# Routing and scatter of a mixture of experts in two steps, with a table of block positions

**Trace summary.** One profiled execution on the slowest core, in us unless ns is written; L12 is line 12 of the kernel. 1 busy time (PEld: TensorE's weight loads), 2 busy tenths in 40 slices (PEclk: granted clock), 3 DMA queues, 4 the chain that ended last, 5 costly groups with the idle time before them and its releaser, 6 DMA issues. The chain is left out here.

```text
span 2272.9 us, 26253 instructions
## 1 busy us (share of the span) xinstructions
PE 1916.0 (84%) x9109; PEld 1503.6 (66%) x9110; DVE 1378.1 (61%) x1999; ACT 900.0 (40%) x1319; POOL 125.4 (6%) x180
## 2 busy tenths in 40 slices
PE   2999998995499999994777899897991799999980
PEld 2677797453388888883766676675551688888870
DVE  4787795335267877665446566663334565758775
ACT  4321123221256666553223343432111465647651
POOL 0000000000200000002210000000003000000005
PEclk9999998996699999997898899998995899999995
DMA  6687673003668888868200000004006576778877
GB/s 226 209 319 261 240 278 116 28 28 141 248 222 301 321 301 300 297 234 312 95 33 17 17 6 12 12 10 158 37 28 247 195 293 225 291 272 318 312 274 287
DMA packets 165900, 427.27 MB, mean 188 GB/s; under 512 B 15740, under 2 KB 33409, under 8 KB 165761
## 3 DMA queue, kind: packets, MB, share of 16 engines
q1 hardware_dynamic: 137116, 319.81, 38.8%
q10 hardware_dynamic: 15274, 54.63, 6.3%
q0 software_dynamic: 13440, 51.91, 6.3%
HBM read 347.10 MB, written 79.22 MB: 188 GB/s over the span
## 5 line engine op out<-in xcount | busy, mean ns | idle before, releaser
L1309 DVE TENSOR_TENSOR w_l<-raw,w_h 128x1024 fp32r<-128x1024 f32 x392 | 453.0, 1217 | 63.8 <-ACT w_h L799 63.6
L799 ACT ACTIVATE w_h<-raw 128x1024 fp32r<-128x1024 f32 x392 | 382.4, 1049 | 192.1 <-PE ps L1570 91.3
L1570 PE MATMUL ps<-w_h,rowsT_h 128*128 128x512 f32 x768 | 305.0, 397 | 4.7 <-DVE rowsT_l L1313 4.7
L1570 PE MATMUL ps<-w_h,rowsT_l 128*128 128x512 f32 x768 | 301.1, 392 | 0.0
L1570 PE MATMUL ps<-w_l,rowsT_h 128*128 128x512 f32 x768 | 300.6, 391 | 0.0
L1570 PE MATMUL ps<-w_h,hidT_h 128*128 128x512 f32 x400 | 161.6, 404 | 12.2 <-DVE hidT_l L1317 12.2
L1570 PE MATMUL ps<-ring,hT_h 128*128 128x512 f32 x512 | 163.1, 400 | 7.3 <-DVE hT_l L1061 7.3
L1570 PEld LDWEIGHTS ps<-w_h,rowsT_h 128*128 128x128 f32 x768 | 145.2, 189 | 34.3 <-DVE rowsT_l L1313 5.5
L1570 PEld LDWEIGHTS ps<-w_h,rowsT_l 128*128 128x128 f32 x768 | 145.0, 189 | 30.7
L1570 PEld LDWEIGHTS ps<-w_l,rowsT_h 128*128 128x128 f32 x768 | 145.2, 189 | 28.9
L1570 PE MATMUL ps<-w_l,hidT_h 128*128 128x512 f32 x400 | 157.3, 393 | 0.0
(11 more groups left out here) (287 smaller groups left out, 3001.4 us busy)
## 6 DMA issues: line engine op xcount, KB each, us to landing
raw<-in_exp_w_gate SPq DMA_DIRECT2D x64, 1024.0 KB, 8.4
raw<-in_exp_w_up SPq DMA_DIRECT2D x64, 1024.0 KB, 7.9
raw<-in_exp_w_down SPq DMA_DIRECT2D x64, 1024.0 KB, 10.8
ada_t<-in_ada_wT SPq DMA_DIRECT2D x96, 512.0 KB, 5.3
rows<-sorted_rows ACTq DMA_DIRECT2D x52, 512.0 KB, 6.3
sorted_rows<-y_sb ACTq DMA_DIRECT2D x52, 512.0 KB, 6.8
sorted_rows<-rt POOLq DMA_DIRECT2D x8, 2240.0 KB, 9.7
xr<-in_x SPq DMA_DIRECT2D x16, 512.0 KB, 10.4
```

Of the source, the lines that this page charges most:

```text
L799: nc.scalar.activation(part_h[n][:, c, :], raw[n][:, c, :], ACT.Copy).then_inc(m.hi[n], 1)
L1309: V.tensor_tensor(part_l[n][:, c, :], raw[n][:, c, :], part_h[n][:, c, :].bitcast(F32), ALU.subtract).then_inc(m.lo[n], 1)
L1570: return nc.tensor.matmul(dst, w, x, start=first, stop=last)
```

**Old kernel.**

| what | value |
|---|---|
| time, median of 3 | 2279.34 us (2277.98 to 2283.14) |
| profiled execution, its own time | 2274.68 us |
| its span in the trace | 2272.9 us |
| PE busy | 1916.0 us (84%) |
| DVE busy | 1378.1 us (61%) |
| ACT busy | 900.0 us (40%) |
| POOL busy | 125.4 us (6%) |
| chain that ended last, PE | 35% of the span |
| chain, POOL | 2% of the span |
| DMA moved | 427.27 MB, mean 188 GB/s |

**Computes.**

```python
def route(h2, router_w, router_b):
    s = sigmoid(h2 @ router_w)                        # T x 16
    sb = (s + router_b).reshape(T, 4, 4)              # 4 groups of 4 experts
    grp_score = top_k(sb, 2)[0].sum(-1)
    g = argmax(grp_score, axis=-1)                    # the best group
    within = take_along_axis(sb, g[:, None, None], axis=1)[:, 0]
    _, loc = top_k(within, 2)                         # its two best experts
    idx = g[:, None] * 4 + loc
    w = take_along_axis(s, idx, axis=1)
    return idx, w / sum(w, axis=-1, keepdims=True)

def moe_ffn(h, ...):
    idx, w = route(h2, router_w, router_b)
    ...   # rows sorted by expert, each expert padded to blocks of 128 rows
    yb = (silu(xr @ w_gate[e]) * (xr @ w_up[e])) @ w_down[e]    # for each block
    y = zeros.at[buf_tok].add(yb * buf_w[:, None])
```

**Modification.** The routing works in two steps. The first (`masks` and `plan_early`, tiles 0 to 4) stands between the halves of the projection of tiles 6 and 7; the second (`plan_late`, tiles 5 to 7) comes after the projection. Early rows take blocks of their own, late rows fill these up and then take blocks behind all early ones, so an expert's blocks need not be neighbours: a table `tab` gives the place of each, and ACT reads it at each load and store of a block. The masks are computed with another algorithm, the expert weights of the output (`weights`) after the plan. The gate and up weights of expert 0 are asked for in quarters behind tiles 2, 4, 6 and 8, and their first split stands ahead of the late routing.

```diff
+EARLY = 5
+N_TAB = MAX_BLOCKS + 4
...
             def load_first(m):
 
-                for n, i in enumerate(TILE_ORDER[m.l]):
-                    sp.wait_ge(mixed, 2 * NT * m.l + 2 * n + 2)
+                def tiles_done(n):
+
+                    sp.wait_ge(m.saved, 16 * (NT * m.l + n))
+                    sp.wait_ge(m.xn, m.n_x + n)
+
+                for i in range(NT):
+                    sp.wait_ge(mixed, 2 * NT * m.l + 2 * i + 2)
+                    if i and i % 2 == 0:
+                        tiles_done(i)
+                        load_half(m, (i - 2) // 4, 0, (i - 2) // 2 % 2)
                     dst = x_res[1][i * P:(i + 1) * P, :] if m.l else x_res[0].rearrange("(b s p) d -> b p s d", b=2, p=PH)[i // PH][i % PH]
                     sp.dma_start(dst, xr[:, i, :]).then_inc(m.saved, 16)
-                sp.wait_ge(m.saved, 16 * NT * m.turn)
-                sp.wait_ge(m.xn, m.n_x + NT)
-                sp.wait_ge(ssq_ok, (2 + 2 * m.l) * NT)
-                for n in range(3):
-                    if n == 2 and m.l:
-                        sp.wait_ge(mix_ok, 4 * NT)
-                    load_matrix(m, n, 0)
+                tiles_done(NT)
+                load_half(m, 1, 0, 1)
+                if m.l:
+                    sp.wait_ge(mix_ok, 4 * NT)
+                load_matrix(m, 2, 0)
...
             def scatter(m):
-                pool.wait_ge(m.plan, m.turn)
                 pool.wait_ge(zeroed, 16 * KD)
                 for i in range(NT):
+                    if i == 0:
+                        pool.wait_ge(m.plan, m.plan_early)
+                    if i == EARLY:
+                        pool.wait_ge(m.plan, m.plan_late)
                     for d in (d_lo, d_hi):
...
+            def scores_of(m, t0, t1):
+                act_e.wait_ge(m.logit, m.n_x + t1)
+                nc.scalar.activation(rt[:, 0, t0 * NE:t1 * NE], ps[:, 6, t0 * NE:t1 * NE], ACT.Sigmoid).then_inc(m.score, 1)
...
+            def route_last(m):
+                act_e.wait_ge(mix_ok, 2 * NT * m.turn)
+                split_hi(m, 0, m.n_in + 16)
+                copy_h2T(m, NT - 1)
+                scores_of(m, EARLY, NT)
...
+                def place(t):
+
+                    return sorted_rows[bass.ds(act_e.value_load(tab[0:1, bass.ds(t, 1)], min_val=0, max_val=ROW_BLOCKS - 1) * P, P), :]
 
                 def load_rows(b):
-                    act_e.dma_start(rows[:], sorted_rows[bass.ds(b * P + P, P), :]).then_inc(m.rows_in, 16)
+                    act_e.dma_start(rows[:], place(b + 2)).then_inc(m.rows_in, 16)
...
-                act_e.wait_ge(m.plan, m.turn)
-                split_hi(0, m.n_in + 16)
+                    act_e.dma_start(place(b), y_sb[:]).then_inc(m.y_out, 16)
+
+                act_e.wait_ge(m.plan, m.plan_all)
                 act_e.wait_ge(m.scattered, 16 * 2 * NT * m.turn)
                 load_rows(0)
...
+            def masks(m, t0, t1):
+
+                nt, c = t1 - t0, slice(t0 * NE, t1 * NE)
+                dve.wait_ge(m.score, m.turn_late if t0 else m.turn_early)
...
+                def first_of(dst, values, top, hit, ranked):
+
+                    ch(V.tensor_reduce(top, values, AX_X, ALU.max))
+                    ch(V.tensor_tensor(hit, values, top.unsqueeze(2).to_broadcast([P, nt, 4]), ALU.is_equal))
+                    ch(V.tensor_tensor(ranked, hit, rank4[:].unsqueeze(1).to_broadcast([P, nt, 4]), ALU.mult))
+                    ch(V.tensor_reduce(top, ranked, AX_X, ALU.max))
+                    ch(V.tensor_tensor(dst, ranked, top.unsqueeze(2).to_broadcast([P, nt, 4]), ALU.is_equal))
+
+                g = sbias.rearrange("p (g j) -> p g j", j=EPG)
+                pairs = rt[:, 2:4, :].rearrange("p a b -> p (a b)")[:, 0:24 * nt].rearrange("p (g x) -> p g x", x=6)
+                ch(V.tensor_tensor(by_expert(sbias), by_expert(s), each_tile(router_bias[:], nt), ALU.add))
+                ch(V.tensor_tensor(pairs[:, :, 0:3], g[:, :, 0:3], g[:, :, 1:4], ALU.add))
+                ch(V.tensor_tensor(pairs[:, :, 3:5], g[:, :, 0:2], g[:, :, 2:4], ALU.add))
+                ch(V.tensor_tensor(pairs[:, :, 5:6], g[:, :, 0:1], g[:, :, 3:4], ALU.add))
+                ch(V.tensor_reduce(quad(0).rearrange("p t g -> p (t g)"), pairs, AX_X, ALU.max))
+                first_of(quad(1), quad(0), one(0), quad(2), quad(3))
...
+                mask_j = mask.rearrange("p (t g j) -> p t g j", g=NG, j=EPG)
+                ch(V.tensor_tensor(mask_j, quad(1).unsqueeze(3).to_broadcast([P, nt, NG, EPG]),
+                                   quad(4).unsqueeze(2).to_broadcast([P, nt, NG, EPG]), ALU.mult))
+                if t0 == 0:
+                    ch(V.memset(mask_all[:, c.stop:c.stop + NE], 0.0))
+                V.tensor_tensor(sM_all[:, c], s, mask, ALU.mult).then_inc(m.mask, 1)
+                dve.wait_ge(m.mask, m.turn_late if t0 else m.turn_early)
...
+            def sum_before(dst, counts):
+
+                work = rt[:, 2:4, :].rearrange("p a b -> p (a b)").rearrange("p (e f) -> p e f", f=NE)
+                ch(V.tensor_tensor(work, lower[:], counts.unsqueeze(1).to_broadcast([P, NE, NE]), ALU.mult))
+                ch(V.tensor_reduce(dst, work, AX_X, ALU.add))
...
+            def destinations(t0, t1):
+
+                c, t = slice(t0 * NE, t1 * NE), slice(t0, t1)
+                ch(V.tensor_tensor(pos_all[:, c], pos_all[:, c], mask_all[:, c], ALU.mult))
+                ch(V.tensor_reduce(pos_hi[:, t], by_expert(pos_all[:, c]), AX_X, ALU.max))
+                ch(V.tensor_reduce(pos_lo[:, t], by_expert(pos_all[:, c]), AX_X, ALU.add))
+                ch(V.tensor_tensor(pos_lo[:, t], pos_lo[:, t], pos_hi[:, t], ALU.subtract))
+                ch(V.tensor_scalar(d_hi[:, t], pos_hi[:, t], -1.0, None, ALU.add))
+                return V.tensor_scalar(d_lo[:, t], pos_lo[:, t], -1.0, None, ALU.add)
+
+            def plan_early(m):
+
+                c = slice(0, EARLY * NE)
+                dve.wait_ge(m.rank, m.turn_early)
+                ch(V.tensor_copy(c_early, ps[:, 7, R_EARLY + c.stop:R_EARLY + c.stop + NE]))
+                blocks_of(n_early, c_early, 0.0)
+                sum_before(p_early, n_early)
+                ch(V.tensor_scalar(base_early, p_early, float(P), float(P + 1), ALU.mult, ALU.add))
+                ch(V.tensor_tensor(by_expert(pos_all[:, c]), by_expert(ps[:, 7, R_EARLY:R_EARLY + c.stop]), each_tile(base_early, EARLY), ALU.add))
+                destinations(0, EARLY).then_inc(m.plan, 1)
+                dve.wait_ge(m.plan, m.plan_early)
...
+            def plan_late(m):
+
+                c, nt = slice(EARLY * NE, NT * NE), NT - EARLY
+                work = rt[:, 6, 0:nt * NE]
+                dve.wait_ge(m.rank, m.turn_late)
+                ch(V.tensor_tensor(nblk, ps[:, 7, R_COUNT:R_COUNT + NE], c_early, ALU.add))
+                blocks_of(nblk, nblk, 1.0)
+                ch(V.tensor_tensor(spill, nblk, n_early, ALU.subtract))
+                sum_before(spill, spill)
+                ch(V.scalar_tensor_tensor(rest_early, spill, float(P), rest_early, ALU.mult, ALU.add))
+                ch(V.tensor_tensor(by_expert(pos_all[:, c]), by_expert(ps[:, 7, R_LATE:R_LATE + nt * NE]), each_tile(base_early, nt), ALU.add))
+                ch(V.tensor_tensor(by_expert(work), by_expert(pos_all[:, c]), each_tile(limit, nt), ALU.is_ge))
+                ch(V.tensor_tensor(by_expert(work), by_expert(work), each_tile(rest_early, nt), ALU.mult))
+                ch(V.tensor_tensor(pos_all[:, c], pos_all[:, c], work, ALU.add))
+                destinations(EARLY, NT).then_inc(m.plan, 1)
+                dve.wait_ge(m.plan, m.plan_late)
...
+            def block_table(m):
+
+                edge, jump = rt[:, 9, 0:2 * NE], rt[:, 10, 0:2 * NE]
+                first, full, apart, above = edge[:, 0:NE], edge[:, NE:], rt[:, 11, 0:NE], rt[:, 11, NE:2 * NE]
+                sum_before(first, nblk)
...
+                ch(V.tensor_tensor(step[:], iota.unsqueeze(2).to_broadcast([P, n, 2 * NE]), edge.unsqueeze(1).to_broadcast([P, n, 2 * NE]), ALU.is_ge))
+                ch(V.tensor_tensor(step[:], step[:], jump.unsqueeze(1).to_broadcast([P, n, 2 * NE]), ALU.mult))
+                ch(V.tensor_reduce(offset, step[:], AX_X, ALU.add))
+                ch(V.memset(tab[:, 0:2], 0))
+                ch(V.scalar_tensor_tensor(tab[:, 2:], offset, 1.0, iota, ALU.add, ALU.add))
+                V.memset(sm[:, 40:41], 0.0).then_inc(m.plan, 1)
...
+            def mix_tile(m, n, temp):
+
+                add_mixed(n, 0, temp, mix_ok, 2 * NT * m.l + 2 * n + 1, mixed)
+                if n == EARLY + 1:
+                    masks(m, 0, EARLY)
+                if n == NT - 1:
+                    plan_early(m)
+                add_mixed(n, 1, temp, mix_ok, 2 * NT * m.l + 2 * n + 2, mixed)
+
+            ch(V.memset(lower[:], 0.0))
+            for e in range(1, NE):
+                ch(V.memset(lower[:, e, 0:e], 1.0))
+            for n in range(4):
```

(252 more changed lines are left out.)

63 lines of the change are left out of this document (23 added, 40 removed).

**Forecast.** Bound: the stretch between each projection and its experts, where TensorE is nearly idle. Last landing 23 us earlier per layer, 46 in two, against 2 us of memsets and about 3 of table reads: 2238 us, range 2224 to 2252.

**Effect.** Faster: a run takes 1.7% less time than it did.

The changed kernel takes 2240.97 us (median of 4, 2238.37 to 2245.27), the kernel before 2279.81 us beside it: a ratio of 0.983, with a 95% interval of 0.9811 to 0.9849, or 38.8 us less. The profiled execution took 2245.27 us (its span: 2243.5 us), the slowest of the four, so its trace shows 29.4 us less than that of before.

The account below looks back on a forecast made before the run.

Parts of the forecast that it names:

- What bounds the stretch: Between each projection and its experts TensorE has almost nothing to do; moving ten of sixteen scatters earlier gains 23 us per layer.
- The late plan: After the projection, routing three tiles: masks 5.5 us, ranks about 3.0, destinations 4.3; late scatter starts near 1732, not 1739.62.
- the shorter queue of logits: At the projection's end, the last logits no longer queue behind those of tile 6: about 2.2 us less.
- Transfers and issues share the limit: Scatters and weights move at some 340 GB/s, so transfers matter as much as issues; last landing about 1747, not 1770.
- Projection of layer 0: In each layer, early ranks and tile 5's logits now stand before the projection's end: about 3.3 us more.
- Table reads by ScalarE: In the experts' blocks, ScalarE's reads of the block table cost about 3 us over some fifty blocks.
- The strongest way to a slower kernel: Two table reads per block delay ScalarE's queue over 1 us in each of fifty blocks: 2290 us; chance of slower 0.04.
- Setup memsets: Memsets added in the setup cost 2 us.

**Why the prediction was right, and which of its steps missed.**

- **What bounds the stretch.** The forecast said that between projection and experts TensorE waits for the routing and then for the scatters, and that the main gain comes from scatters sent before the routing is complete. It was 2238 us, measured were 2240.97 us. The main cause is shown: with all sixteen scatters of a layer held back until the last three tiles are routed, and everything else of the change in place, the kernel took 2273.85 us. By the medians 32.9 of the 38.8 us come from the ten scatters that POOL now issues ahead of this late routing. Before, the sixteen took 20.9 us to issue after the plan; now six take 7.4. The shares do not add up: with the early scatters kept and only expert 0's weights late, 12.4 us were lost, so part of the gain needs both.
- **The late plan.** For the routing of the last three tiles 5.5 us of masks, 3.0 of ranks and 4.3 of destinations were forecast, 12.8 from the sigmoid to the first late scatter. The trace of layer 1 has 5.67 (1711.18 to 1716.85), 3.27 (to 1720.12) and 4.70 (to 1724.82), 13.6 in all. From the projection's end to the first of these operations it is 13.5 us, not 15.3, so the shorter queue of logits gave 1.8 us where 2.2 were forecast. Measured from the projection's start, the late scatter begins at 156.5 us where 155.8 was forecast. The new masks are 26 DVE operations of 3 to 72 columns, one each 0.22 us; the old ones were 40 of 8 to 128 columns, one each 0.23 us. So their number is the price.
- **Transfers and issues share the limit: the average was right, the rate was not.** The forecast took 8.4 MB of scatters and 2.1 MB of weights in 30.5 us, 340 GB/s, as the rate at which the transfers must run, and put the gain at 23 us a layer. (13.5 MB at that rate from 1709 on would have ended at 1749, a gain of 21; the forecast used 1747.) From the projection's start to the first expert matmul the gain was 20.7 us in layer 0 (212 to 191) and 21.6 in layer 1 (202 to 180). From the first scatter on, 350 GB/s are moved in the 38.9 us to the last landing in layer 1, 343 in the 30.6 us before; the windows, kernel before and then after:

```profile
1739.60:1770.20 30.60, 0.00 (x0) 0.00 (x0) 5.77 (x6) 3.66 (x4) 17.26 (x16) 0.50 0.90 343
```

```profile
1701.70:1740.60 38.90, 11.26 (x54) 10.64 (x53) 25.83 (x78) 4.77 (x6) 19.52 (x16) 0.51 0.90 350
```

  These are means of a slow start and a full stretch. In the full stretch the DMA engines move 418 GB/s in both kernels, and before the change they stood idle for the 10 us ahead of the first scatter (1 GB/s); two windows of the kernel before, then one of the kernel after:

```profile
1729.00:1739.00 10.00, 0.00 (x0) 0.00 (x0) 8.61 (x41) 0.00 (x0) 0.00 (x0) 0.50 0.00 1
1750.00:1765.00 15.00, 0.00 (x0) 0.00 (x0) 0.00 (x0) 0.00 (x0) 8.71 (x10) 0.50 1.03 418
```

```profile
1711.00:1736.00 25.00, 3.17 (x14) 3.06 (x14) 18.81 (x72) 0.15 (x1) 11.66 (x11) 0.50 1.03 418
```

  So the transfers run earlier, in time in which the engines had nothing to move, and not faster. That 340 GB/s gave nearly the right end is partly luck: the slow start came back, 147 and 279 GB/s in the first two stretches of 5 us from 1701. With expert 0's weights asked for late and split late the kernel took 2253.39 us, 12.4 more. The Trainium skill, DMA: Bandwidth & Descriptors, section "Specifications", states a fabric ceiling of 435 GB/s and an HBM limit of about 358 GB/s per core; the 418 GB/s here lie well above the second and 4% below the first.
- **Projection of layer 0: the step that missed.** The forecast charged each projection 3.3 us for the logits of tile 5 and the early ranks. Layer 1 paid 3.2, layer 0 8.6. The rest is a wait that the forecast did not see: the logits of a tile used to stand between its second projection half and the transposes of the next tile, and gave DVE time to add the residual and normalise `v_tok`. Moved between the halves, they uncover that work, seven waits instead of three. With the logits of tiles 0 to 3 put back, the waits for `v_tok` fell from 19.5 us (seven) to 14.1 (three), the projection took 137.0 us instead of 143.6 and the kernel 2235.45 us. Layer 1 has no `v_tok` to wait for and did not change.
- **Table reads by ScalarE: a term that was mis-sized.** 3 us were charged for some fifty blocks. From the first expert matmul of layer 1 to the end of the span it is 495.06 us before and 495.18 after, at a granted clock of 0.94 in both: 0.1 us for 25 blocks. In layer 0 the first to the last expert matmul took 440.7 us before and 442.1 after. PE's waits there are the same, 6.1 and 2.4 us, and the granted clock of the first 10 us was 0.75 and not 0.82, so how much of the 1.4 us is the table's stays open; 1.5 us is all that the experts' blocks of both layers lost. The strongest way to a slower kernel, over 1 us for each block, thus has no weight here; ScalarE is busy for 272.6 of the 495 us.
- **Setup memsets.** 2 us were charged; the twenty memsets stand right ahead of the first normalised tile on DVE and take 2.8 us (386.23 to 389.04), and PE's wait for that tile grew by 2.9 us (7.6 to 10.5).

Together, 20.7 + 21.6 us from the projections' starts to the first expert matmuls, less 2.9, is 39.4 us in the traces; the medians lie 38.8 apart. The sum leaves out the latent projections (5.8 us longer in this one trace, which shows only 29.4 us of gain in all) and some 4 us of small pieces, so its closeness is in part chance. The forecast had 46 us of gain and 5 of cost. The traces have 42.3 of gain, 2.9 of cost for the memsets and at most 1.5 for the table. Part of the fit is an offset inside layer 0: the missed 5.3 us of waits stand against a stretch from the projection's end to the first expert matmul that gained 29.3 us, 4.5 more than in layer 1. There the next expert's weights were asked for only at 579.83, when the last scatter had landed, and the first rows could be asked for 4.8 us after its issue, not 8.4.

**What to carry to other kernels.**

Where a stage waits for a complete plan and then sends many transfers in a row, count the issues as well as the bytes: sending those whose place can be fixed early, with a table that joins the pieces later, was worth 32.9 us here; without it the rest of the change brought 6. Look at what else runs on the DMA engines in that stretch, at whether they stand idle ahead of it, and where a held transfer would land instead. And before moving small TensorE work to another place, look at which engine used the time that it covered.

**What the runs showed of the hardware that was not expected.**

- Holding 2.1 MB of weights back halved the landing of the last scatter (7.62 to 3.80 us) and doubled the next load of 512 KB (3.24 to 7.51 us); the sum stayed within 0.5 us. A load from ScalarE's queue is slowed by weights from SyncE's queue about as much as a scatter of GpSimd's is. The Trainium skill, DMA: Bandwidth & Descriptors, section "SWDGE vs HWDGE vs iDMA", says that each DMA engine takes its software-fed queue (GpSimd's) and its hardware-fed ones in turn; that sharing fits the scatter's 7.62 us beside the weights and 3.80 without them.
- Of the 32 scatter issues of the changed kernel a few took 1.9 to 2.1 us and not 0.95, the first three of layer 1 (2.07, 1.99, 1.95) among them. The same is seen before the change, so it cost nothing new; what makes them long was not tested.
- Ranks for three tiles in fourteen short matmul passes of 16 to 48 columns took 3.2 us, the ranks before in four passes of 128 columns 1.2 us, both at a granted clock of 0.5 (1.2 GHz). So a short pass cost 0.23 us on average and a wide one 0.31, and the split into more passes took more time than the columns saved.
